# Bias rows in three row groups, one partial sum of squares, the newest past key's value row broadcast once, new gaps in differential attention, and merge tokens loaded elsewhere

## Chip, cores and metric

One Trainium2 chip, all 8 of its cores. Each core computes the output for its own 128 tokens (and reads all 1024). The time is that of the slowest core, in microseconds (us) on the device.

## What is computed

One decoder layer and a final norm, on x of 1024 tokens by 1024 features, all in float32. Cut to what matters here:

```
h = rmsnorm(x); (hq, hf, hi, hg, sq, sk, sv, dq, dk, dv, gates) = split(h @ w_in)
y_a = hgrn2(hq, hf, hi, hg) @ w_hgrn_out        # gated recurrence, 4 heads of 128
y_b = stick_breaking(sq, sk, sv) @ w_sb_out     # 8 heads of 64
y_c = diff_attention(dq, dk, dv) @ w_diff_out   # 4 heads, two maps each, T5 bias by distance
x = x + (sigmoid(g_a) y_a + sigmoid(g_b) y_b + sigmoid(g_c) y_c) @ w_out
x = x + (silu(conv3(rmsnorm(x) @ w_up).gate) * conv3(...).val) @ w_down
return rmsnorm(x)
```

rmsnorm divides by the root of the mean of squares over the 1024 features. In the recurrence a core needs, for its 128 own tokens, the state that all earlier tokens leave: a sum over past keys of key times value, each with a decay. In differential attention the bias of a query and a key is a table entry, chosen by their distance (32 buckets).

## The kernel before

Each core holds its own tokens first and the past ones behind them in falling order, in 8 chunks of 128 tokens. Features lie on the partitions. Weights come in units of 128x1024 (512 KB), 150 of them, in a fixed order (`UNITS`), through a ring of 30 slots: `raw` (9), `raw_w` (8), `raw_k` (8), `raw_v` (1), `raw_a` (4). The later ones lie in space that other tensors leave: `raw_v` is in use once the differential attention is over. `make_places` gives each unit its slot and the step at which its load is issued; all loads are issued by the sync engine (SP), in order, and one that waits holds all behind it.

The work of all engines follows one list of steps, `ORDER`, that `make_order` (L266) writes: mostly `mm` steps, one product of eight (or four) of a group, and between them, at hand-set places, steps of other kinds. Each engine walks the list and does its share of a step, with semaphores for what comes from another. So an engine's program order is the list's, and a step that waits holds all that stands behind it. TensorE (PE) writes four groups in turn into banks 0 to 3; a group begins only when the bank's last content was evacuated. Banks 4 to 7 belong to the other steps. Products with past tokens are made in three passes of a high and a low part (L467 to L469), those with the own tokens in plain float32 (L1547).

The stages and the names that the change touches:

- Start. Chunks are loaded (`load_x`, L722), and SP's first issues (L763 to L771) are x(0), small, units 0 and 1, x(1), units 2 and 3, x(2) to x(4). For each chunk q: ScalarE (ACT) squares it (step `sq`), VectorE (DVE) adds eight tiles to four and four to two (step `add`, L1424, L1426), PE sums the `PARTIAL` = 2 tiles over the partitions with a matmul each against ones (step `sum`, L1701; for chunks 0 and 1 also `column`, L1692), ACT makes the inverse root, DVE multiplies (L1459), ACT and DVE write high and low part (`hT`, L1465). The value products of a chunk wait for its low part.
- Bias rows (step `rows`, L1708). The table (32 buckets) times a 0/1 matrix `hot` of 32 x 1280 gives the bias by distance for 4 heads, in three matmuls of 512, 512 and 256 columns into banks 5, 6 and 7. DVE adds a mask (L1446), and the rows go to DRAM.
- Recurrence. For each head u, step `hg_turn` (L1710): PE turns the key of the newest past token, a column of `k128`, into a row (L1717, bank 7), which ACT copies (`krow`), then transposes the 7 past tiles of keys (L1722) as soon as ACT has them (`hg_x`). Step `hg_state` (L1724): PE sums key times value over 7 tiles (L1732), and adds the newest key's part apart, a product with one row on the contracted side (L1735). DVE joins the two (L1472).
- Differential attention, between the gate products and the branch products. Per head u: `da_logits` for two halves of the keys (PE L1814, six matmuls on 64 rows each; DVE adds the bias and takes the maximum, L1517, and the second half's matmuls wait until DVE has read the first from banks 4 and 5), ACT's exp, `da_comb` (DVE, L1404 to L1409, gives the weights), `da_turn` (PE transposes them, L1824), `da_pv` (PE L1835). The list `da` (L378 to L384) has pairs of a number and a step; the step's place is the sum of the numbers of the pairs ahead of it (L391), scaled to the products there are:

```
da += [(6, ("da_logits", u, 0)), (5, ("da_logits", u, 1)), (5, ("da_exp", u)), (6, ("da_pv", u - 1)),
       (9, ("da_comb", u)), (14, ("da_turn", u))]
run(work, [(DA_FIRST + sum(gap for gap, _ in da[:i]) * (len(work) - DA_FIRST - DA_REST) // length, step)
           for i, (_, step) in enumerate(da)])
```

  GpSimd adds a causal pad to each head's bias rows (L844) once they are there. DVE also copies each finished gate (L1219), in list order.
- Merge and MLP. At step `x_own`, after the last value product, SP loads the own tokens `x_own`, the taps `conv` and `final_w` (L811 to L813). DVE adds `x_own` to the products of w_out (L1227), and waits for both. Then the norm (L1842), a start of the output sums (L1846), and the MLP: 22 times two up groups and one down product. The first four up groups are interleaved (`together=BANKS`), part by part, as DVE writes the normed tiles (L1531). ACT and DVE evacuate an up group in three steps (L986, L1300, L1303).

## Time and profile before

| | us |
|---|---|
| median of 3 runs | 615.9 (615.31 to 632.78) |
| profiled execution | 613.83 |
| its span, slowest core (5) | 611.9 |
| spans of the cores | 607.8 to 611.9 |
| PE matmul busy | 593.5 (97%) |
| PE weight load busy | 526.7 (86%) |
| DVE / ACT / GpSimd busy | 267.8 / 226.3 / 171.3 |
| DMA traffic | 89.36 MB, mean 146 GB/s, up to 335 GB/s |

A time is the device time of the slowest core. The span goes from a core's first to its last instruction; the 1.9 us between span and execution lie around it. Starts in the trace are measured, ends of matmuls are modelled, so "busy" can cover a short wait.

### The profile page before, as it was taken

The page shows a single profiled execution, that of the slowest core. Times are in us where ns is not written, and L with a number is a line of the kernel's source. Part 1 is how long each engine was busy: PE and PEld are TensorE (multiplying, and loading weights), DVE is VectorE, ACT ScalarE, POOL GpSimd, SP SyncE. Part 2 cuts the span into 40 slices and gives each one's busy share as a digit, 9 for nine tenths or more (in the row PEclk, how much of TensorE's full clock was granted, in tenths as well). Part 3 has the DMA queues.
Part 4 walks back from the last instruction along what each step waited for, and adds up shares of the span by engine and source line. Part 5 has one row for each costly group of instructions (what it writes and reads, how often), then busy time and mean ns, then how long its engine had stood idle before and what let it go on. Part 6 is the DMA issues. An engine that isn't in the chain of part 4 may idle for free.

```text
span 611.9 us, 10139 instructions; the slowest of 8 cores (607.8 to 611.9 us)
## 1 busy us (share of the span) xinstructions
PE 593.5 (97%) x4034; PEld 526.7 (86%) x4034; DVE 267.8 (44%) x519; ACT 226.3 (37%) x453; POOL 171.3 (28%) x141
## 2 busy tenths in 40 slices
PE   4999999999999999999999999999999899999996
PEld 4978787888889778789999888798899899999995
DVE  4786214445554078666400111245533225444443
ACT  4664135442222165555511111122450225444445
POOL 0000263221004575554143000401100302444443
PEclk9999999999999999999999999999999999999999
DMA  8395165111001342001010324997689999999000
GB/s 241 103 304 169 36 187 191 35 35 35 0 1 35 105 139 70 35 34 35 2 70 12 128 85 134 266 287 230 211 259 328 335 315 335 334 319 336 28 2 34
DMA packets 25869, 89.36 MB, mean 146 GB/s; under 512 B 2984, under 2 KB 4136, under 8 KB 25824
## 3 DMA queue, kind: packets, MB, share of 16 engines
q1 hardware_dynamic: 25824, 88.73, 45.8%
q8 instruction: 32, 0.52, 0.4%
q14 instruction: 13, 0.11, 0.1%
HBM read 88.18 MB, written 0.54 MB: 145 GB/s over the span
## 4 chain that ended last, share of the span: by engine, by line
PE 90%; DMA 4%; DVE 3%; ACT 1%; issue 1%; SPq 0%; DVEq 0%; ACTq 0%
PE ps L1547 26%; PE ps L467 16%; PE ps L469 16%; PE ps L468 16%; PE ps L1556 3%; DMA conv<-in_conv 2%; PE ps L1645 2%; PE ps L1814 1%; DMA raw<-in_weights 1%; PE ps L1653 1%; PE ps L1732 1%; PE ps L1758 1%; PE ps L1665 1%; PE ps L1835 1%; PE ps L1701 1%
## 5 line engine op out<-in xcount | busy, mean ns | idle before, releaser
L467 PE MATMUL ps<-W,hT 128*128 128x256 f32 (+1 forms) x256 | 85.7, 335 | 0.3 <-DVE hT L1465 0.3
L468 PE MATMUL ps<-W,hT 128*128 128x256 f32 (+1 forms) x256 | 83.2, 325 | 0.0
L469 PE MATMUL ps<-W,hT 128*128 128x256 f32 (+1 forms) x256 | 83.0, 324 | 0.0
L467 PE MATMUL ps<-hT,W 128*128 128x512 f32 x192 | 77.3, 403 | 0.0
L469 PE MATMUL ps<-hT,W 128*128 128x512 f32 x192 | 76.1, 396 | 0.0
L468 PE MATMUL ps<-hT,W 128*128 128x512 f32 x192 | 76.0, 396 | 0.0
L828 POOL TENSOR_SCALAR W<-raw 128x1024 fp32r<-128x1024 f32 x20 | 21.5, 1075 | 183.5 <-PE ps L469 183.5
L1547 PEld LDWEIGHTS ps<-h_own,raw 128*128 128x128 f32 x480 | 56.2, 190 | 3.8 <-issue 3.1
L1547 PE MATMUL ps<-h_own,raw 128*128 128x130 f32 x480 | 58.1, 276 | 0.0
L467 PEld LDWEIGHTS ps<-W,hT 128*128 128x128 f32 x256 | 48.6, 190 | 4.9 <-issue 1.4
L469 PEld LDWEIGHTS ps<-W,hT 128*128 128x128 f32 x256 | 48.8, 190 | 4.1
L468 PEld LDWEIGHTS ps<-W,hT 128*128 128x128 f32 x256 | 48.6, 190 | 3.4 <-issue 0.2
L838 POOL TENSOR_TENSOR W<-raw,W 128x1024 fp32r<-128x1024 f32 x20 | 48.2, 2412 | 1.7
L469 PEld LDWEIGHTS ps<-hT,W 128*128 128x128 f32 x192 | 36.1, 188 | 8.8
L467 PEld LDWEIGHTS ps<-hT,W 128*128 128x128 f32 x192 | 36.1, 188 | 8.1
L468 PEld LDWEIGHTS ps<-hT,W 128*128 128x128 f32 x192 | 36.2, 189 | 7.7
L1300 DVE SCALAR_TENSOR_TENSOR c<-ps,conv,c 128x128 f32<-128x128 f32 x44 | 15.4, 350 | 52.4 <-ACT c L986 52.4
L986 ACT ACTIVATE c<-ps,conv 128x128 f32<-128x128 f32 x44 | 20.1, 460 | 41.8 <-PE ps L1547 41.6
L1207 DVE TENSOR_TENSOR k<-ps,k 128x512 fp32r<-128x512 f32 x8 | 5.5, 692 | 66.9 <-ACT k L942 66.9
L838 POOL TENSOR_TENSOR W_late<-raw,W_late 128x1024 fp32r<-128x1024 f32 x8 | 18.9, 2358 | 43.9 <-ACT W_late L909 43.9
L1547 PE MATMUL ps<-h,raw_w 128*128 128x130 f32 x208 | 26.0, 275 | 0.7 <-DVE c L1303 0.7
L1547 PEld LDWEIGHTS ps<-h,raw_w 128*128 128x128 f32 x208 | 24.8, 190 | 1.2 <-DVE c L1303 0.8
(260 smaller groups left out, 1130.3 us busy)
## 6 DMA issues: line engine op xcount, KB each, us to landing
raw<-in_weights SPq DMA_DIRECT2D x82, 512.0 KB, 8.5
raw_w<-in_weights SPq DMA_DIRECT2D x35, 512.0 KB, 13.7
raw_k<-in_weights SPq DMA_DIRECT2D x23, 512.0 KB, 15.4
xr<-in_x SPq DMA_DIRECT2D x8, 512.0 KB, 8.9
raw_a<-in_weights SPq DMA_DIRECT2D x8, 512.0 KB, 16.4
da_bias<-bias_rows SPq DMA_DIRECT2D x4, 448.0 KB, 9.3
raw_v<-in_weights SPq DMA_DIRECT2D x2, 512.0 KB, 16.2
x_own<-in_x_own SPq DMA_DIRECT2D x1, 520.0 KB, 13.0
```

The source lines that it names most:

```text
L467: eng.matmul(out, a_hi, b_hi, start=start, stop=False, skip_group_check=True)
L468: eng.matmul(out, a_hi, b_lo, start=False, stop=False, skip_group_check=True)
L469: return eng.matmul(out, a_lo, b_hi, start=False, stop=stop, skip_group_check=True)
L828: return pool.tensor_scalar(out_ap, in_ap, 1.0, 0.0, ALU.mult, ALU.add)
L838: pool.tensor_tensor(ring(n, 1), raw_of(SPLITS[n]), f32(ring(n, 0)), ALU.subtract).then_inc(s["lo_pool"], 1)
L986: act.activation(c[:, f % C_SLOTS, i], bank(g % BANKS)[:, OWN], ACT.Identity, bias=taps[:, 3:4], scale=taps[:, 2:3]).then_inc(s["c0_ok"], 1)
L1300: dve.scalar_tensor_tensor(out=ci, in0=ps_g[:, 1:1 + P], scalar=taps[:, 1:2], in1=ci, op0=ALU.mult, op1=ALU.add).then_inc(s["c1_ok"], 1)
L1547: return pe.matmul(bank(g % BANKS)[:, 0:NQ], raw_of(n)[:, kt], moving, start=first, stop=last, skip_group_check=True)
L1556: return pe.matmul(bank(g % BANKS)[:, cols], x_of(q)[:, k], raw_of(unit)[:, k], start=k == 0, stop=k == KT - 1, skip_group_check=True)
L1645: mm = pe.matmul(bank(4 + h)[:, NQ * n:NQ * (n + 1)], k_sb[rows, u % 2, key_rows(j)], q_sb[rows, u % 2], start=True, stop=True, skip_group ...
L1653: mm = pe.matmul(later, masks[:, 1 if i % NB == 0 else 3], sp_hl[:, i % NS, part], start=False, stop=False, skip_group_check=True)
L1665: mm = pe.matmul(later, masks[:, (0, 2, 2, 2, 4)[b]], sp_hl[:, i % NS, part], start=b == 0 and part == 0, stop=b == NB - 1 and part == 1, ...
```

## The change

- `rows`: `hot` is cut into three parts of 427 columns, which lie on partitions 0 to 31, 32 to 63 and 64 to 95, each with its own copy of the table. The three matmuls have 427, 427 and 426 columns.
- `add` and `sum`: for chunks 2 to 7 DVE adds the last two tiles too, and PE makes one matmul in place of two.
- Recurrence: in the first `hg_turn` PE makes one matmul of the newest past token's value row (512 values) against a row of ones, so that it stands on all partitions of bank 6; ACT copies it (`vrow`). Per head ACT scales 128 of its columns by `k128` into `S128`, and DVE adds the rest to that. L1717 and L1735 are gone.
- `da`: other numbers.
- SP: unit 2 is issued ahead of x(1); `x_own` and `conv` are loaded at `da_load`, behind the first two loads of bias rows, into space of their own; `raw_v` gets a second slot, and with it later units other slots.
- MLP: the first four up groups are interleaved two by two.

```diff
-PARTIAL = 2
+def partials(q):
+    return 2 if q < 2 else 1
+ROW_PART = -(-ROW // ROW_GROUPS)
-RAW_SLOTS, W_RAW, K_RAW, V_RAW, A_RAW = 9, 8, 8, 1, 4
+RAW_SLOTS, W_RAW, K_RAW, V_RAW, A_RAW = 9, 8, 8, 2, 4
@@ make_order
-        da += [(6, ("da_logits", u, 0)), (5, ("da_logits", u, 1)), (5, ("da_exp", u)), (6, ("da_pv", u - 1)),
-               (9, ("da_comb", u)), (14, ("da_turn", u))]
+        da += [(5, ("da_logits", u, 0)), (5, ("da_logits", u, 1)), (4, ("da_exp", u)), (5, ("da_pv", u - 1)),
+               (8, ("da_comb", u)), (18, ("da_turn", u))]
...
-    run(parts_of(*sequence[:BANKS], together=BANKS))
+    run(parts_of(*sequence[:BANKS], together=2))
@@ sync
             load_unit(1)
+            load_unit(2)
             load_x(1)
-            load_unit(2)
             load_unit(3)
...
                     load_bias(0)
                     load_bias(1)
+                    sp.dma_start(x_own[:], dram["x_own"]).then_inc(s["x_own_in"], 16)
+                    sp.dma_start(conv[:], dram["conv"]).then_inc(s["x_own_in"], 16)
...
                 elif kind == "x_own":
                     sp.wait_ge(s["da_pv"], HEADS)
-                    sp.dma_start(x_own[:], dram["x_own"]).then_inc(s["x_own_in"], 16)
-                    sp.dma_start(conv[:], dram["conv"]).then_inc(s["x_own_in"], 16)
@@ scalar
-                    act.wait_ge(s["krow_ps"], u + 1)
-                    at_least(act, s["state_ps"], u)
-                    act.activation(krow[:], bank(7)[0:1, 0:P], ACT.Copy).then_inc(s["krow_ok"], 1)
+                    if u == 0:
+                        act.wait_ge(s["vrow_ps"], 1)
+                        act.activation(vrow[:], bank(6), ACT.Copy).then_inc(s["vrow_ok"], 1)
+                        act.wait_ge(s["vrow_ok"], 1)
+                    act.wait_ge(s["tiny_ok"], 2 * u + 2)
+                    act.activation(S128[:, u], vrow[:, P * u:P * (u + 1)], ACT.Identity, scale=k128[:, u:u + 1]).then_inc(s["newest_ok"], 1)
@@ vector
-                    dve.tensor_tensor(squares[:, 0:PARTIAL], squares[:, 0:PARTIAL], squares[:, PARTIAL:2 * PARTIAL],
-                                      ALU.add).then_inc(s["sq_sum_ok"], 1)
+                    two = dve.tensor_tensor(squares[:, 0:2], squares[:, 0:2], squares[:, 2:4], ALU.add)
...
+                        dve.tensor_tensor(squares[:, 0], squares[:, 0], squares[:, 1], ALU.add).then_inc(s["sq_sum_ok"], 1)
...
-                    dve.scalar_tensor_tensor(out=S128[:, u], in0=S129[:], scalar=f128[:, u:u + 1], in1=bank(6)[:, P:2 * P],
+                    dve.wait_ge(s["newest_ok"], u + 1)
+                    dve.scalar_tensor_tensor(out=S128[:, u], in0=S129[:], scalar=f128[:, u:u + 1], in1=S128[:, u],
@@ tensor
-                        pe.matmul(bank(5 + i)[0:HEADS, 0:cols.stop - cols.start], hot[:, ROW:ROW + HEADS], hot[:, cols],
+                        rows, count = slice(BUCKETS * i, BUCKETS * (i + 1)), min(ROW - ROW_PART * i, ROW_PART)
+                        pe.matmul(bank(5 + i)[0:HEADS, 0:count], hot[rows, ROW_PART:ROW_PART + HEADS], hot[rows, 0:count],
...
-                    pe.wait_ge(s["tiny_ok"], 2 * u + 2)
-                    at_least(pe, s["krow_ok"], u)
-                    pe.matmul(bank(7)[0:1, 0:P], k128[:, u:u + 1], ident[:], start=True, stop=True,
-                              skip_group_check=True).then_inc(s["krow_ps"], 1)
+                        out_wait(pe, g_of("V", HG, RIGHT, 1))
+                        pe.matmul(bank(6), ones[0:1, :], v_plain[0:1, 1, 0], start=True, stop=True).then_inc(s["vrow_ps"], 1)
...
-                    pe.wait_ge(s["krow_ok"], u + 1)
-                    pe.matmul(bank(6)[:, P:2 * P], krow[:], v_plain[0:1, 1, 0, cols], start=True, stop=True,
-                              skip_group_check=True).then_inc(s["state_ps"], 1)
```

What this does to PE's order shows at two places. The first is differential attention, from the transposes of head 0 (`ident,da_lg`) to those of head 1; between them are the two halves of head 1's logits (`k,da_q`), head 0's value product (`da_wT,v_plain`) and gate products (`h_own` with a weight tile). Before:

```order
L1824 MATMUL ps<-ident,da_lg 128x128 x8
L1547 MATMUL ps<-h_own,raw_w 128x130 x16
L1814 MATMUL ps<-k,da_q 128x512 x6
L1547 MATMUL ps<-h_own,raw_w 128x130 x5
L1814 MATMUL ps<-k,da_q 128x512 x6
L1547 MATMUL ps<-h_own,raw_w 128x130 x9
L1835 MATMUL ps<-da_wT,v_plain 128x130 x8
L1547 MATMUL ps<-h_own,raw_w 128x130 x4
L1547 MATMUL ps<-h_own,raw 128x130 x10
L1824 MATMUL ps<-ident,da_lg 128x128 x8
```

With the change (L1836, L1562, L1826 and L1847 are the same lines under new numbers):

```order
L1836 MATMUL ps<-ident,da_lg 128x128 x8
L1562 MATMUL ps<-h_own,raw_w 128x130 x19
L1826 MATMUL ps<-k,da_q 128x512 x6
L1562 MATMUL ps<-h_own,raw_w 128x130 x4
L1826 MATMUL ps<-k,da_q 128x512 x6
L1562 MATMUL ps<-h_own,raw_w 128x130 x8
L1847 MATMUL ps<-da_wT,v_plain 128x130 x8
L1562 MATMUL ps<-h_own,raw_w 128x130 x4
L1562 MATMUL ps<-h_own,raw 128x130 x8
L1836 MATMUL ps<-ident,da_lg 128x128 x8
```

There are three more gate products ahead of the logits and fewer behind them: 8 + 4 + 8 in place of 9 + 4 + 10 between the second half and the transposes, and 4 in place of 5 between the halves.

The second place is the start of the MLP: the norm's sum (`sq2`), the first part of the output sums (`x2`), and the first up products (`h2`; ps0 holds banks 0 and 1, ps1 banks 2 and 3). Before:

```order
L1842 MATMUL ps2<-sq2,ones 128x130 x8
L1846 MATMUL ps3<-ident,x2 128x128 x8
L1547 MATMUL ps0<-h2,raw_k 128x130 x2
L1547 MATMUL ps1<-h2,raw 128x130
L1547 MATMUL ps1<-h2,raw_w 128x130
```

With the change:

```order
L1854 MATMUL ps2<-sq2,ones 128x130 x8
L1858 MATMUL ps3<-ident,x2 128x128 x8
L1562 MATMUL ps0<-h2,raw_k 128x130 x16
L1562 MATMUL ps1<-h2,raw 128x130
L1562 MATMUL ps1<-h2,raw_w 128x130
```

Before, the products of ps0 and ps1 take turns, two and two; now all 16 of the first pair come before the second pair's.

## Rows read from the trace of the kernel before

**Rows 1.** Spans and granted TensorE clock of two of the cores.
```profile
core 1: 610.9 us, clock 1.000
...
core 5: 611.9 us, clock 1.000
```

**Rows 2.** Waits of TensorE on core 5 (us in total, times, longest).
```profile
PE ps L1547 <- DVE x L1227: 1.8, 1, 1.8
PE ps L1824 <- DVE da_lg L1409: 1.2, 3, 0.7
PE ps L1547 <- DVE c L1303: 0.7, 1, 0.7
...
PE ps L467 <- DVE hT L1465: 0.3, 1, 0.3
```

**Rows 3.** Waits of TensorE on core 1.
```profile
PE ps L1547 <- DVE x L1227: 1.0, 1, 1.0
PE ps L1824 <- DVE da_lg L1409: 0.8, 3, 0.4
```

**Rows 4.** Chain that ended last, core 5: start, us, what.
```profile
35.42 0.46 PE ps L1701 x4
...
61.11 2.24 PE ps L1708 x6
...
214.82 0.67 PE ps L1645 x8
...
512.69 3.58 PE ps L1547 x32
```

**Rows 5.** TensorE, 8 to 41 us, in order of time: start, us, what [idle before <- releaser].
```profile
8.54 3.78 PE L1556 MATMUL ps<-raw,xr 128*128 128x128 f32 x16 [8.54 <-DMA raw<-in_weights]
...
13.82 3.86 PE L1556 MATMUL ps<-raw,xr 128*128 128x128 f32 x32
...
40.37 0.47 PE L467 MATMUL ps<-W,hT 128*128 128x512 f32 x1 [0.30 <-DVE hT L1465]
```

**Rows 6.** VectorE in the same stretch.
```profile
34.53 0.42 DVE L1426 TENSOR_TENSOR sq<-sq 128x256 f32<-128x256 f32 x1
```

**Rows 7.** TensorE, the first two heads of the recurrence.
```profile
100.92 0.98 PE L1722 MATMUL ps<-ident,hg_e 128*128 128x128 f32 x7 [0.36 <-ACT hg_e L961]
...
109.01 0.48 PE L1735 MATMUL ps<-v_plain,hg_krow 1*128 1x128 f32 x2
109.43 0.50 PE L467 MATMUL ps<-hT,W 128*128 128x512 f32 x1
...
115.67 0.38 PE L1717 MATMUL ps<-ident,hg_k 128*1 128x128 f32 x2
115.98 0.99 PE L1722 MATMUL ps<-ident,hg_e 128*128 128x128 f32 x7
```

**Rows 8.** TensorE, differential attention, heads 1 and 3.
```profile
412.32 1.39 PE L1547 MATMUL ps<-h_own,raw_w 128*128 128x130 f32 x10
413.80 0.95 PE L1814 MATMUL ps<-k,da_q 64*128 64x512 f32 x6
...
419.48 2.40 PE L1547 MATMUL ps<-h_own,raw 128*128 128x130 f32 x20
422.29 1.09 PE L1824 MATMUL ps<-ident,da_lg 128*128 128x128 f32 x8 [0.40 <-DVE da_lg L1409]
...
451.54 1.09 PE L1824 MATMUL ps<-ident,da_lg 128*128 128x128 f32 x8 [0.17 <-DVE da_lg L1409]
```

**Rows 9.** VectorE in the same stretch.
```profile
413.05 0.69 DVE L1517 CUSTOM_DVE_ANT_0 da_lg<-ps,da_bias 128x512 f32<-128x512 f32 x1
...
419.68 0.29 DVE L1219 COPY sig<-ps 128x130 f32<-128x130 f32 x1 [2.58 <-PE ps L1547]
...
430.94 1.30 DVE L1396 TENSOR_TENSOR small<-small 128x2 f32<-128x2 f32 x1
```

**Rows 10.** GpSimd in the same stretch.
```profile
430.13 2.08 POOL L844 TENSOR_TENSOR da_bias<-da_bias,da_pad 128x896 f32<-128x896 f32 x1 [11.08 <-DMA da_bias<-bias_rows]
```

More of the change, by code:

```diff
@@ L613, in program @@
         raw_k = sb(region_b, "raw_k", [P, K_RAW, KT, P])
+        x_own = sb(region_b, "x_own", [P, KT, NQ])
+        conv = sb(region_b, "conv", [P, 2 * FT, 4])
         region_b.close()
-        x_own = sb(region_b, "x_own", [P, KT, NQ])
         x2 = sb(region_b, "x2", [P, KT, NQ])
@@ L1442, in _ @@
                     dve.tensor_scalar(da_onorm, da_onorm, 1.0 - LAM_INIT, None, ALU.mult)
[L1443 to L1444 removed]
+                    for i in range(ROW_GROUPS):
+                        cols = slice(ROW_PART * i, min(ROW, ROW_PART * (i + 1)))
                         dve.wait_ge(s["row_ps"], i + 1)
@@ L1690, in _ @@
                     pe.wait_ge(s["sq_sum_ok"], q + 1)
-                    for i in range(PARTIAL):
-                        mm = pe.matmul(bank(6 + q)[:, 0:1], sq[:, q, i], ones[:, 0:1], start=i == 0, stop=i == PARTIAL - 1,
+                    for i in range(partials(q)):
+                        mm = pe.matmul(bank(6 + q)[:, 0:1], sq[:, q, i], ones[:, 0:1], start=i == 0, stop=i == partials(q) - 1,
                                        skip_group_check=True)
@@ L1699, in _ @@
                     at_least(pe, s["ln_ok"], q - 1)
-                    for i in range(PARTIAL):
-                        mm = pe.matmul(bank(4 + q % 2)[:, 0:CHUNK], ones[:], sq[:, q % 2, i], start=i == 0, stop=i == PARTIAL - 1)
+                    for i in range(partials(q)):
+                        mm = pe.matmul(bank(4 + q % 2)[:, 0:CHUNK], ones[:], sq[:, q % 2, i], start=i == 0, stop=i == partials(q) - 1)
                     mm.then_inc(s["ss_ok"], 1)
@@ L1908 @@
                             np.zeros((P, 1), np.float32), const.pop("sel")], axis=1)
-    const["hot"] = np.concatenate([const["hot"], a["rel_bias"]], axis=1)
+    hot = np.pad(const["hot"], ((0, 0), (0, ROW_GROUPS * ROW_PART - ROW)))
+    const["hot"] = np.concatenate([np.concatenate([part, a["rel_bias"]], axis=1) for part in np.split(hot, ROW_GROUPS, axis=1)])
     shared = {
```

34 lines of the change are left out of this document (19 added, 15 removed).

## Prediction

> **What bounds the kernel now.** Read the spans of the cores first [rows 1]: core 5 is the slowest with 611.9 us, and the page gives its TensorE (PE) 593.5 us of work, 97% of the span. No other engine is above 44%. So the time is PE's instructions plus PE's pauses, and an edit counts only if it takes an instruction out of PE's row or changes a pause. Next, PE's waits [rows 2]: apart from the 8.5 us before the first weights there are 1.8 us before a merge product (for x_own, which lands late), 1.2 us in three waits for the attention weights, 0.7 us at the start of the MLP, and 0.3 us for a normed chunk. Core 1 has 1.0 us instead of 1.8 us and 0.8 us instead of 1.2 us [rows 3]. As the slowest core is timed, a wait that only some cores have is worth less than its 1.8 us. A last point on reading: ends of matmuls are modelled in the trace, so I take distances between starts. In the chain of waits a plain own-row product (two records) costs 3.58 us / 16 = 0.224 us [rows 4]; call that one product.
>
> **The change, part by part (us of PE's row on core 5).**
>
> *Bias rows.* Before, three matmuls of 512, 512 and 256 columns, one after another: 2.24 us [rows 4]. After, 427 columns each, on rows 0 to 31, 32 to 63 and 64 to 95. Evidence that row groups overlap: four 64-row products of 130 columns take 0.67 us in the stick-breaking logits [rows 4], where four full ones would take 4 x 0.224 = 0.90 and two pairs 0.45; so pairs do overlap, with some 0.2 us of overhead. Three groups at once: 427 of 1,280 columns of 2.24 = 0.75, plus a share of that overhead, 0.13: 0.88 us. Gain 1.36 us; bounds: 0 (no overlap, same columns) and 1.5. In the Trainium skill, TensorE: Matmul & The Clock Gate (Why this matters for your kernels) has four groups of 32 rows run 3.07 times as fast as one after another. At that efficiency, an estimate from the page's figure, three groups would be 2.3 times as fast: 0.97 us, a gain of 1.27. The 0.67 us agrees in kind: the pairs overlap and fall short of half.
>
> *One partial sum from chunk 2 on.* Six chunks lose one matmul of two; the pair costs 0.46 us [rows 4], so one is 0.23 and six are 1.4 us on paper. VectorE (DVE) gets six more adds of 128x128. For chunks 2 to 4 I count nothing: there PE already waits 0.3 us for chunk 4 [rows 2, 5], and the chain behind it runs through DVE. The add for chunk 4 ended at 34.95 us [rows 6] and its sum is at 35.42 in the chain [rows 4]; DVE now has two further adds before that point, some 0.25 to 0.3 us each (the 256-column one takes 0.42), so this sum starts about 0.3 us later, and is 0.23 us shorter. Net +0.1. Chunks 5 to 7 keep their 3 x 0.22 = 0.65. Gain 0.55 us; bounds -0.3 and 1.4.
>
> *Value row once.* Each head loses the key-row transpose, 115.98 - 115.67 = 0.31 us, and the one-row product, 109.43 - 109.01 = 0.42 us [rows 7]. Heads 1 to 3 gain 3 x 0.31, all four gain 0.42: 2.6 us. At head 0 the 512-column broadcast comes in. The transposes there started at 100.92 after 0.36 us of idle time; without the 0.31 us PE would be at the place at 100.2, and the broadcast (four times 128 columns, 4 x 0.21, plus 0.2) holds it until 101.25. Cost 0.33. Gain 2.3 us; bounds 1.1 (columns alone: 8 x 0.224 less 4 x 0.224, at head 0 half hidden before) and 2.7. ScalarE (ACT) copies 512 columns once and scales a 128x128 tile per head in place of a copy of one row. That puts head 0's copy of the transposes some 0.8 us later; the product that needs it comes 5 us behind, so it is hidden.
>
> *Merge tokens and taps loaded earlier.* x_own and conv now go out behind the second bias row load, at 382 us instead of 469. Nothing waits for them any more: gain 1.8 us on core 5, 1.0 on core 1 [rows 2, 3]. What they are put ahead of are nine weight loads. PE reaches the first of those tiles (raw, 419.48, [rows 8]) more than 30 us later, so 1.9 us of traffic (0.6 MB at 330 GB/s by the page's highest slices) stays covered. If that cover were gone it would cost those 1.9 us. The space that comes free is a second late weight slot; every MLP tile is already loaded tens of us ahead, so 0.
>
> *First four up groups in pairs.* Before, all four banks fill together and the fifth group waits 0.7 us for bank 0's taps [rows 2]. In pairs, bank 0 is complete 16 products (3.6 us) before. Gain 0.7 us. The normed tiles are now wanted every two products (0.45 us) and DVE makes one in under 0.3.
>
> *The table of gaps in differential attention.* In this list a number is the gap behind its step, so 14 to 18 behind the transposes, with less behind logits, exp, value product and combination, brings the transposes nearer to the logits that they depend on. The two orders shown above say so: between the end of head 1's second logits and its transposes PE had 9 + 4 + 10 = 23 own-row products beside the value product, and has 8 + 4 + 8 = 20. Heads 2 and 3 also lose three. Three products are 0.67 us less cover. What is waited for hardly comes earlier: DVE starts the combination behind a gate copy that itself waits for PE (419.68, [rows 9]), and that copy stands one product (0.22 us) nearer in head 1 and where it was in heads 2 and 3. Head 1's wait goes from 0.40 [rows 8] to 0.40 + 0.67 - 0.22 = 0.85 us, head 3's from 0.17 [rows 8] to 0.84. Head 2's is the rest of the 1.2, so 0.67, and holds a stall of DVE (below); on core 1 it is the rest of 0.8, about 0.2, and grows to 0.85, which I take for core 5 too. Sum 2.5 us against 1.2: 1.3 us lost. Second, first and second logits of a head are now four products apart, not five (head 3: five, not six). PE cannot go faster there: 413.80 - 412.32 = 1.48 us passes for five products worth 1.12 [rows 8], because DVE still reads the banks (0.69 us for each half, [rows 9]). The product that is taken away is paid again elsewhere: 0.22 + 0.22 + 0.16 = 0.6. Together 1.9 us lost; on core 1, whose waits were shorter, 2.4. Bounds: 0 (the waits stay as they were) and 3.5, if DVE is held again as at 430.94, where a 128x2 maximum took 1.30 us until GpSimd's 2.08 us bias add was over [rows 9, 10].
> The order puts head 2's logits some two products later against that add, which itself waits for a transfer, so the value holds no such stall.
> In the Trainium skill, SBUF — State Buffer (SBUF: two separate sides) says that a DVE operation with two SBUF inputs and a GpSimd one that reads SBUF exclude each other for a whole instruction. The 1.30 us agrees. By that rule the second wait would be up to 1.1 us longer wherever the two meet, and the sum -3.4 for -4.5.
>
> **Sum.** Core 5: -1.36 - 0.55 - 2.3 - 1.8 - 0.7 + 1.9 = -4.8, so 607.1. Core 1: 610.9 - 4.9 - 1.0 + 2.4 = 607.4. The slowest core goes from 611.9 to 607.4: -4.5 us. The profiled execution took 613.83 us, so its like would take 609.3. The median of the runs before is 615.9, 2.1 us above the profiled one; on that scale 611.4 us.
>
> **The rivals.**
> *A. The gaps cost nothing* (or help). For: the waits before differ from core to core (0.8 to 1.2), so the chain has play. Against: the count of products. Then -4.5 - 2.2 = -6.7: 609.2 us.
> *B. Narrow products do not get cheaper.* The row groups run one after another and the one-row products were only columns. For: no matmul of 32 rows runs beside another in this trace. Against: the 0.67 us pairs. Loses 1.36 + 1.2: 614.0 us.
> *C. The change does not do what it is called.* "Transposes later" would be +3 products of cover; the order shows less. If the named effect came, the three waits would go too, 1.0 us more than in A: -7.7, 608.2 us.
> *D. Slower: the second chunk of x arrives behind the third weight tile.* Place: the start. The first eight products take 3.78 us for 16 records and the next sixteen 3.86 us for 32 [rows 5]: PE runs at half its pace for its first 5 us, though the profile grants 1.00 throughout. If x(1), now 1.6 us later or more, makes PE stand at the second sum (17.5 us), a new stretch at half pace could follow: 3.0 us standing and 2.6 us for a stretch of 5.3 us at half pace are 5.6 us, more than the 4.5 won: 617.0 us. It decides from 4.5 us. Against: the square of x(1) had more than 3 us to spare before that sum, and PE's later pauses (1.8 us) bring no slower pace.
>
> **How the numbers follow.** My forecast 55%, A 15%, B 17%, C 5%, D 4%, the rest is spread. Likeliest: 611.4 us. The range holds B and A: 608 to 616.5, its upper end with 2 us for the scatter of a median. 2%, about what a measurement tells from no change, is 12.3 us here; no case reaches it on the fast side, and on the slow one only D with more on top. Faster 0.01, within 0.97, slower 0.02.
>
> **What would show it.** Right: the three row products start within 0.1 us of each other and the group takes under 1.0 us; no wait for x_own or for the taps at the fifth up group; the transposes of heads 1 to 3 each wait 0.6 to 1.1 us; the first transposes of the recurrence start some 0.3 us later against the end of the gates. Wrong: waits before these transposes below 0.4 us (A, C); 2 us for the bias rows (B); a pause of PE between 15 and 25 us (D), or one before a gate group near 420 us.

## The result

The changed kernel took 633.47 us in the median of 9 executions (629.26 to 650.96); before, run beside it, 616.35 us (10 executions, 614.45 to 675.32). On record stands a ratio of 1.029, 95% interval 1.027 to 1.032: slower by more than 2%, where 611.4 us (608 to 616.5) was forecast with a chance of 0.02 for slower.

In 13 of the 14 executions of the changed kernel on record (the nine of the median are among the 13) one or more pairs of cores (0 and 1, 2 and 3, 4 and 5, 6 and 7) had a mean granted TensorE clock of 0.905 to 0.952, and the ratio sets such executions against the shorter ones of before. Of before only the times are on record here: 4 of its 10 took 632.78 to 675.32 us, the others 614.45 to 616.79; I take the four for the same case. The remaining execution of the changed kernel took 611.44 us. The profiled one, 629.26 us, shows both kinds of core. Its spans and granted clocks, where [rows 1] had 611.9 us on core 5:

```profile
core 0: 607.9 us, clock 1.000
...
core 3: 605.7 us, clock 1.000
...
core 5: 608.6 us, clock 0.998
core 6: 627.3 us, clock 0.948
core 7: 624.5 us, clock 0.952
```

Six cores are at 605.7 to 608.6 us, where the forecast had 607.4 for the slowest. Two are 16 to 20 us longer. The work of PE in stretches on core 6 and then on core 5 of the same execution (stretch in us, its length, busy us and instructions of each engine, granted clock, DMA share, GB/s):

```profile
16.00:20.00 4.00, 4.00 (x36) 4.00 (x35) 4.00 (x5) 3.94 (x8) 0.00 (x0) 0.90 0.87 289
20.00:170.00 150.00, 150.00 (x747) 130.33 (x746) 70.21 (x102) 55.40 (x102) 28.54 (x21) 0.81 0.32 103
170.00:185.00 15.00, 15.00 (x78) 13.15 (x78) 8.51 (x16) 4.14 (x10) 0.00 (x0) 0.90 0.01 1
185.00:600.00 415.00, 410.60 (x2971) 371.45 (x2970) 169.29 (x370) 143.50 (x298) 131.84 (x111) 1.00 0.52 165
...
20.00:170.00 150.00, 148.43 (x829) 125.19 (x829) 81.11 (x123) 60.19 (x115) 28.65 (x21) 1.00 0.35 103
```

From 18 us on, core 6 is granted 0.81 of full speed, for 160 us, and 1.00 again afterwards. In 150 us it gets through 747 matmuls where core 5 gets through 829. At the first logits of head 1 of differential attention it is 16.9 us behind core 5 (425.29 and 408.37 us), with waits up to there that are at most 0.1 us longer. Another 1.6 us come from a short stretch at half clock at 438 us, behind a wait of 1.98 us; such stretches are read below.

The waits of PE on core 5, against [rows 2] (us in total, times, longest), without the 8.8 us before the first weights and one of 0.2 us:

```profile
PE ps L1836 <- DVE da_lg L1418: 3.7, 3, 2.0
PE ps L1755 <- DVE hg_S L1487: 0.9, 3, 0.3
PE ps L1680 <- POOL sb_sp L886: 0.8, 1, 0.8
PE ps L1826 <- DVE small L1532: 0.6, 2, 0.3
PE ps L1716 <- issue: 0.4, 1, 0.4
PE ps L473 <- DVE hT L1479: 0.3, 1, 0.3
```

The waits for x_own (1.8 us) and for the taps (0.7 us) are gone. Those before the transposes of differential attention (L1824 before, L1836 now) have grown from 1.2 to 3.7 us, those before its logits (L1826) are visible now, and the recurrence has three new ones at its halo products (L1755: two matmul rows that apply a head's state to the own tokens). The 0.8 us for GpSimd (L1680, in stick-breaking) is a wait that comes and goes from core to core: 0.2 us on core 1 before, none on core 1 now.

Where the change acts earlier, PE of core 5, in order of time, against [rows 4, 5, 7]:

```profile
21.84 0.39 PE L1716 MATMUL ps<-sq,ones 128*128 128x128 f32 x2
22.07 4.18 PE L1571 MATMUL ps<-raw,xr 128*128 128x128 f32 x36
...
34.74 0.46 PE L1716 MATMUL ps<-sq,ones 128*128 128x128 f32 x2 [0.37 <-issue]
...
59.66 0.89 PE L1723 MATMUL ps<-hot 32*4 32x427 f32 x6
60.48 0.50 PE L473 MATMUL ps<-W,hT 128*128 128x512 f32 x1
...
104.87 1.72 PE L1746 MATMUL ps<-v_plain,hg_xT 128*128 128x128 f32 x14
106.35 0.48 PE L473 MATMUL ps<-hT,W 128*128 128x512 f32 x1
...
111.85 0.38 PE L1755 MATMUL ps<-oT,hg_S 128*128 128x1 f32 x2 [0.34 <-DVE hg_S L1487]
...
112.32 0.47 PE L473 MATMUL ps<-hT,W 128*128 128x512 f32 x1
```

Read it by starts. The bias rows take 60.48 - 59.66 = 0.82 us (2.24 before, [rows 4]; by starts 63.27 - 61.04 = 2.23). A sum for chunk 2 takes 0.23 us. The value products of a head of the recurrence take 106.35 - 104.87 = 1.48 us, where before it was 107.36 to 109.43, 2.07 us. But the halo products of head 0, 0.59 us before (114.21 to 114.80, from the start of the product ahead of them to the one behind), now take 1.21 us with their wait (111.11 to 112.32).

### The profile page after: what moved, and what is told of

It is laid out like the page before. It is cut to its first block, busy times and chain, and to the rows that moved or that the text cites. A ratio compares the mean times of both kernels' runs of the same rounds, so it can differ in the third digit from the quotient of the medians.

```text
span 627.3 us, 10093 instructions; the slowest of 8 cores (605.7 to 627.3 us)
## 1 busy us (share of the span) xinstructions
PE 608.6 (97%) x4008; PEld 545.2 (87%) x4008; DVE 269.9 (43%) x525; ACT 226.7 (36%) x454; POOL 171.2 (27%) x141
## 4 chain that ended last, share of the span: by engine, by line
PE 95%; DVE 2%; DMA 1%; issue 1%; ACT 1%; SPq 0%; ACTq 0%
PE ps L1562 29%; PE ps L473 17%; PE ps L475 17%; PE ps L474 17%; PE ps L1571 3%; PE ps L1660 2%; PE ps L1746 1%; PE ps L1826 1%; DMA raw<-in_weights 1%; PE ps L1668 1%; PE ps L1770 1%; PE ps L1680 1%; PE ps L1847 1%; PE ps L1836 1%; PE ps L1735 1%
## 5 line engine op out<-in xcount | busy, mean ns | idle before, releaser
L473 PE MATMUL ps<-W,hT 128*128 128x256 f32 (+1 forms) x256 | 88.9, 347 | 0.0
L474 PE MATMUL ps<-W,hT 128*128 128x256 f32 (+1 forms) x256 | 86.2, 337 | 0.0
L475 PE MATMUL ps<-W,hT 128*128 128x256 f32 (+1 forms) x256 | 86.0, 336 | 0.0
L473 PE MATMUL ps<-hT,W 128*128 128x512 f32 x192 | 79.8, 416 | 0.0
L475 PE MATMUL ps<-hT,W 128*128 128x512 f32 x192 | 78.5, 409 | 0.0
L474 PE MATMUL ps<-hT,W 128*128 128x512 f32 x192 | 78.5, 409 | 0.0
L1562 PEld LDWEIGHTS ps<-h_own,raw 128*128 128x128 f32 x480 | 60.5, 203 | 3.8 <-issue 3.1
L1562 PE MATMUL ps<-h_own,raw 128*128 128x130 f32 x480 | 62.2, 289 | 0.0
L473 PEld LDWEIGHTS ps<-W,hT 128*128 128x128 f32 x256 | 51.1, 200 | 4.6 <-issue 1.4
L475 PEld LDWEIGHTS ps<-W,hT 128*128 128x128 f32 x256 | 51.2, 200 | 4.1
L474 PEld LDWEIGHTS ps<-W,hT 128*128 128x128 f32 x256 | 51.0, 199 | 3.5 <-issue 0.3
L475 PEld LDWEIGHTS ps<-hT,W 128*128 128x128 f32 x192 | 38.1, 199 | 8.6
L473 PEld LDWEIGHTS ps<-hT,W 128*128 128x128 f32 x192 | 38.2, 199 | 7.7
L474 PEld LDWEIGHTS ps<-hT,W 128*128 128x128 f32 x192 | 38.2, 199 | 7.5
L1562 PE MATMUL ps<-h,raw_w 128*128 128x130 f32 x224 | 27.7, 275 | 0.0
L1571 PE MATMUL ps<-raw,xr 128*128 128x128 f32 x128 | 18.9, 317 | 8.9 <-DMA raw<-in_weights 8.9
L1562 PEld LDWEIGHTS ps<-h,raw_w 128*128 128x128 f32 x224 | 26.8, 191 | 0.6
```

The lines of the kernel that those rows point to most:

```text
L473: eng.matmul(out, a_hi, b_hi, start=start, stop=False, skip_group_check=True)
L474: eng.matmul(out, a_hi, b_lo, start=False, stop=False, skip_group_check=True)
L475: return eng.matmul(out, a_lo, b_hi, start=False, stop=stop, skip_group_check=True)
L1562: return pe.matmul(bank(g % BANKS)[:, 0:NQ], raw_of(n)[:, kt], moving, start=first, stop=last, skip_group_check=True)
L1571: return pe.matmul(bank(g % BANKS)[:, cols], x_of(q)[:, k], raw_of(unit)[:, k], start=k == 0, stop=k == KT - 1, skip_group_check=True)
```

## The experiments

Two questions were open: what made the granted clock fall, and what each part of the change is worth where it didn't. Four further occasions, each on another chip and each with its own runs of before on that chip. Times are medians; "fallen" counts the executions in which a pair of cores or more had a mean granted clock below 0.98, and "undisturbed" is the median of the others. Kernels of different occasions are best compared by their ratios to before, whose undisturbed median was 0.5 us higher in the first; in occasion 3 before has one undisturbed execution, and no ratio is given.

```
kernel                                        us   fallen  undisturbed  ratio to before, 95%
occasion 1: before                        615.38   1 of 17   615.4
  e1  before, third weight unit first     614.30   0 of 12   614.3     0.9986 0.9972-0.9999
  e2  after, x(1) first again             611.78   1 of 6    611.5     0.9940 0.9917-0.9963
  e3  e2 with the old gaps                608.46   1 of 6    608.5     0.9881 0.9860-0.9902
  e4  after, two partial sums             611.55   2 of 7    611.1     0.9930 0.9910-0.9950
occasion 2: before                        615.01   3 of 17   614.9
  e5  after, unedited                     610.97   0 of 6    611.0     0.9936 0.9919-0.9953
  e6  after, old gaps                     624.57   4 of 7    607.5     0.9880 0.9861-0.9899
  e7  before, start order + single sums   616.93   6 of 13   614.7     0.9995 0.9979-1.0012
  e8  e3, four up units together          629.94   4 of 7    608.7     0.9898 0.9874-0.9922
occasion 3: before                        635.50  10 of 11   614.9
  e9  after, unedited                     628.72   4 of 6    611.4
  e10 e3, halo products later             628.27   7 of 8    606.8
  e11 e3, key rows again                  627.53   4 of 7    609.7
  e12 e3, x_own loaded late again         614.63   2 of 6    614.6
occasion 4: before                        616.79   7 of 17   614.9
  e13 after, unedited                     627.16   5 of 7    610.4     0.9914 0.9881-0.9947
  e14 before, new gaps                    625.75   7 of 14   615.7     1.0016 0.9994-1.0038
  e15 e10, transposes truly later         605.21   0 of 4    605.2     0.9829 0.9807-0.9851
  e16 e15, third weight unit first        604.95   3 of 7    604.7     0.9821 0.9799-0.9842
```

**What makes the clock fall.** In the profile on record the fall begins at 18 us. Of the change only the order of the first loads lies ahead of that, and the single sums begin right behind. My first theory was that the load order does it.

```
e1, on before:
-            load_x(1)
             load_unit(2)
+            load_x(1)
e2, on after: the same edit backwards
e3, on e2:
-    ... (10, ("da_comb", 0)), (21, ("da_turn", 0))]
+    ... (10, ("da_comb", 0)), (18, ("da_turn", 0))]
-        da += [(5, logits 0), (5, logits 1), (4, exp), (5, pv), (8, comb), (18, turn)]
+        da += [(6, logits 0), (5, logits 1), (5, exp), (6, pv), (9, comb), (14, turn)]
e4, on after:
-    return 2 if q < 2 else 1
+    return 2
```

> The kernel before, with one edit: unit 2 is issued ahead of x(1). Theory T (the start order makes a pair of cores fall to a granted clock of 0.81 at some 17.5 us): the executions look like those of the changed kernel, at least 8 of 10 with one or more pairs of cores at a mean clock of 0.95, and 627 to 636 us for them; ratio to the kernel before 1.02 to 1.03. Rival R (something else in the change, the DMA of the bias table or what comes later, does it): low clocks as often as in the kernel before, 3 or 4 of 10, ratio 1.00 within 0.4%. An execution in which all cores stay at 1.00 takes 614 to 617 us by both.

> The changed kernel, with x(1) issued ahead of unit 2 again, all other edits kept. Theory T: low clocks as seldom as in the kernel before (under half of the executions), the others at 609 to 612 us, ratio 0.992 to 0.997. Rival R: still nine of ten executions with a pair of cores at 0.95 and 627 to 634 us, ratio 1.02 to 1.03.

> As the last one, and the old numbers in the list of differential attention. My theory of the gaps: the waits of TensorE before the weights' transposes, 3.2 to 3.7 us in the changed kernel, go back to 0.7 to 1.6 us and some 0.6 us between the halves of the logits come back too, so executions with all cores at 1.00 take 606 to 609 us, 2 to 3 us less than with the new gaps. Rival (the waits only move): the same 609 to 612 us.

> The changed kernel with two partial sums for every chunk, the new start order kept. Theory T: low clocks as often as in the changed kernel, since both orders of work are the same until 21 us; ratio 1.02 to 1.03. Rival P (the third addition per chunk on VectorE, or the shorter sums, tip the clock): low clocks in under half of the executions, ratio near 1.00. On cores at 1.00 the spans grow by 0.3 to 0.8 us against the changed kernel, for 3 to 6 matmuls of 0.22 us.

The theory failed: e1 had no fallen pair in 12 executions, and a time a little under before's. e4, with the changed start order, came to 611.1 us in five of seven. So either the load order and the sums act only together, or the fall does not belong to the kernel.

> The changed kernel, unedited, on the chip and the occasion of this call. In its first measurement, 13 of its 14 executions had one or more pairs of cores (0/1, 2/3, 4/5 or 6/7) at a mean granted clock of about 0.95 with spans of 624 to 632 us; before had such a pair in 4 of 10. The two edits tried since in the other call (start order back, partial sums back) had it in 1 of 6 and 2 of 7, with before at 1 of 17. Theory D (the fall of the granted clock belongs to the occasion: chip and moment, and the changed kernel is no likelier to see it than before is): here fewer than half of the executions have a pair at 0.95, and their share is like that of before in this call; the median is 611 to 612.5 us, 3 to 4 us under before. Theory C (start order and single partial sum together draw the fall): a pair at 0.95 in at least 7 of 10, median 627 to 634 us, while before stays at 614 to 617.

> After with the gap numbers of differential attention as before; the third weight unit still ahead of x(1), the single partial sums as in after. Where no pair of cores is at 0.95: 608 to 609 us by the theory that the new gaps cost PE 3.3 us at its waits for the weighted sums (they showed 3.7 us on core 5 with the new gaps), against 611 to 612 if start order and gaps were one effect. Theory C: pairs at 0.95 in most executions, as e5, since the granted clock falls at 17.5 us, long before the gaps matter; theory D: as few as before has in this call.

> Before with two parts of the change alone: the third weight unit ahead of x(1), and the single partial sum for chunks 2 to 7. These are the only parts that act ahead of the moment at which the granted clock fell (17.5 us). Theory C: pairs of cores at 0.95 in most executions, 630 to 636 us. Theory D: no more of them than before has in this call, and a time of 613 to 615 us (the sums give 0.5, the start order 0.5 to 1).

e5 shows that the kernel's code alone does not make the fall: the very kernel that had a fallen pair in 13 of 14 executions had none in 6, while before beside it had 3 of 17. Its ratio is 0.9936 (0.9919 to 0.9953). e7 met both theories' numbers in part (6 of 13), but e5, which has both suspects, had none. In e7's profile the fall is in another place. Core 0, columns as above:

```profile
380.00:400.00 20.00, 20.00 (x167) 15.73 (x166) 7.45 (x25) 2.67 (x7) 6.76 (x5) 1.00 0.95 271
400.00:420.00 20.00, 20.00 (x155) 18.82 (x155) 7.48 (x23) 5.39 (x11) 2.79 (x4) 0.87 0.84 258
420.00:560.00 140.00, 139.48 (x988) 134.73 (x988) 49.82 (x142) 44.13 (x83) 23.89 (x13) 0.81 0.90 281
560.00:580.00 20.00, 20.00 (x151) 19.11 (x150) 8.52 (x23) 9.14 (x19) 9.43 (x4) 0.95 0.82 244
```

The same 0.81 for about the same time, but from 406 us on (0.86 in the stretch of 405 to 410 us): nothing that the kernel does at 18 us is needed for it. And e14 below, which has neither the new start nor the single sums, falls at 18 us like the kernel on record. Its core 6:

```profile
16.00:20.00 4.00, 4.00 (x35) 4.00 (x34) 3.70 (x5) 3.24 (x7) 0.00 (x0) 0.88 0.95 306
20.00:170.00 150.00, 150.00 (x744) 128.24 (x743) 65.03 (x90) 52.39 (x97) 28.56 (x21) 0.81 0.35 103
```

So neither of the two edits that act ahead of the fall is needed for a fall at that place. The changed kernel on two more occasions:

> The changed kernel, unedited, a third time. So far: 13 of 14 executions with a pair of cores at a mean granted clock near 0.95 on the first occasion (before: 4 of 10), 0 of 6 on the second (before: 3 of 17). Theory D (the fall of the granted clock belongs to the occasion, not to the change): their share is within what before shows in this call, median 610.5 to 612 us wherever it is under half. Theory C2 (the change raises the chance of a fall, though it does not fix it): clearly more of them than before in this call, say at least 3 of 6 against at most 3 of 17.

> The changed kernel, unedited, a fourth time, on whichever chip this call gets. Executions with a pair of cores at a mean granted clock near 0.95, changed kernel against before: 13 of 14 against 4 of 10, 0 of 6 against 3 of 17, 4 of 6 against 10 of 11. Theory D (the share belongs to the occasion): again a share near that of before in this call, and where no pair fell 610 to 612.5 us. Theory C2 (the change raises the share): clearly above that of before.

Changed kernel against before, occasion by occasion: 13 of 14 against 4 of 10, 0 of 6 against 3 of 17, 4 of 6 against 10 of 11, 5 of 7 against 7 of 17. These are the first measurement and occasions 2 to 4. In occasion 3, before itself has a median of 635.50 us. So the share differs between occasions more than anything else shown here. If kernel and share were unrelated within an occasion, the four occasions would give 9.9 + 0.8 + 4.9 + 3.5 = 19.1 fallen executions of the changed kernel (each the total share times its executions); there were 22. An excess of that size or more has a chance of 0.11. But the first measurement by itself (13 of 14 against 4 of 10) would be a chance of 0.01, and in occasion 2 the edited kernels e6 to e8 had 14 of 27 where before and e5 had 3 of 23. Whether the kernel changes the share, or only the moment at which each was run, stays open.

**The gaps of differential attention.** e3 against e2 gives 3.1 us (undisturbed), e6 against e5 3.5 us, by one table of numbers. The forecast was 1.9 us on core 5 and 2.4 on core 1. Where it goes, on core 5 of the changed kernel: VectorE, GpSimd and PE around head 1's combination, against [rows 8 to 10]:

```profile
413.11 2.01 DVE L1405 TENSOR_TENSOR small<-small 128x2 f32<-128x2 f32 x1
...
418.89 1.29 DVE L1418 SCALAR_TENSOR_TENSOR da_lg<-da_lg,small 128x1024 f32<-128x1024 f32 x1
```
```profile
413.01 2.09 POOL L850 TENSOR_TENSOR da_bias<-da_bias,da_pad 128x896 f32<-128x896 f32 x1 [12.26 <-DMA da_bias<-bias_rows]
```
```profile
420.23 1.09 PE L1836 MATMUL ps<-ident,da_lg 128*128 128x128 f32 x8 [2.05 <-DVE da_lg L1418]
421.16 3.75 PE L1562 MATMUL ps<-h_own,raw 128*128 128x130 f32 x32
424.83 0.96 PE L1826 MATMUL ps<-k,da_q 64*128 64x512 f32 x6
...
427.20 0.97 PE L1826 MATMUL ps<-k,da_q 64*128 64x512 f32 x6 [0.32 <-DVE small L1532]
...
435.47 1.09 PE L1836 MATMUL ps<-ident,da_lg 128*128 128x128 f32 x8 [0.84 <-DVE da_lg L1418]
```

The maximum of two numbers per row takes 2.01 us, because it starts 0.10 us behind GpSimd's bias add and ends when that ends; undisturbed (head 2) the same row has 0.16 us. That is 1.85 us more. On core 1 the add had started earlier, the maximum took 0.76 us, and all three heads waited 0.85 us: the value without a stall, as heads 2 and 3 of core 5 have it, so the first 0.6 us of a stall are covered. On core 5 the rest comes out at the transposes, 2.05 instead of 0.85 us. The stall itself is not the table's doing: e3, with the old gaps, has 1.57 us at the same place on core 5, but waits only 0.9 us for it, with three products more of cover.

In some executions a wait of this size costs twice. Core 5 of e5 waited 1.90 us at the same place:

```profile
419.76 1.66 PE L1836 MATMUL ps<-ident,da_lg 128*128 128x128 f32 x8 [1.90 <-DVE da_lg L1418]
421.22 4.87 PE L1562 MATMUL ps<-h_own,raw 128*128 128x130 f32 x32
426.02 0.96 PE L1826 MATMUL ps<-k,da_q 64*128 64x512 f32 x6
```
```profile
416.00:420.00 4.00, 2.10 (x19) 1.00 0.50 182
420.00:422.00 2.00, 2.00 (x12) 0.53 0.86 294
422.00:424.00 2.00, 2.00 (x13) 0.61 0.86 202
424.00:426.00 2.00, 2.00 (x19) 1.00 0.26 65
```

The granted clock (after the busy PE time of each stretch) falls to half, the 1.2 GHz level, behind a stretch in which PE worked 2.10 of 4 us. From the transposes to the next logits it is 426.02 - 419.76 = 6.26 us, where the run above has 424.83 - 420.23 = 4.60: 1.66 us more. Core 6 of the kernel on record has the same behind its 1.98 us (clock 0.50 from 438 to 440 us), core 5 beside it, with 2.05 us, has not.

> Before with the new gap numbers of differential attention alone. Forecast on record: 1.9 us lost on core 5, 2.4 on core 1, so 617.5 against 615. From the later runs (after 610.97 against 607.5 with the old gaps): 3.3 us, so 618.3; waits before the transposes of 2.5 us (no stall of VectorE behind GpSimd's bias add) to 3.7 us (with it), and the one before head 1's up to 2 us on cores where the add meets the 128x2 maximum. Rival: before's own waits for x_own hide it, since that product waits for a load and not for TensorE: then some of it is absorbed, 616.

```
e14, on before: the two lines of the gap table as in the change, nothing else
```

In the kernel before, the same table costs 0.8 us (615.7 against 614.9, the undisturbed median of before on that occasion; ratio 1.0016, 0.9994 to 1.0038, which includes no loss at all). My number failed and the rival held: the waits before the transposes are there (2.5 us on every core), but the wait for x_own behind them has shrunk from 1.8 to 0 on core 5 and from 1.0 to 0.2 on core 1. What is lost at the transposes is mostly won back there, on these two cores. It is not so on all: core 4, the longest undisturbed one of e14's profile (615.1 us), has 1.0 us where it had none in before.

**x_own.** The other side of the same thing:

> The kernel of e3 with the loads of x_own and of the taps back behind the last value product of differential attention. My forecast: their early load gives 1.8 us on a core like core 5, 1.0 us on one like core 1, so 609.5 to 610.3 here, with a wait of 1.0 to 1.8 us before the merge product. Rival, from e1, where core 5 waited 0.3 us and core 1 not at all for x_own in a kernel that still loads it late: the wait was mostly chance, and the time stays at 608.5 to 609.

```
e12, on e3: the DMAs of x_own and conv move from the "da_load" step back to "x_own"
```

614.6 us against 608.5: the early load is worth 6.1 us by the medians, not 1.8, and neither theory had that. Of e12's four undisturbed executions three took 614.6 us and one 612.20; the profile is of that last one, so it can show 3.7 us of the 6.1, and the rest has no trace. Core 1 of it, waits of PE, then PE in order of time, then stretches:

```profile
PE ps L1562 <- DVE x L1236: 3.4, 1, 3.4
```
```profile
482.48 9.08 PE L1562 MATMUL ps<-m,raw_k 128*128 128x130 f32 x64 [3.45 <-DVE x L1236]
491.39 1.95 PE L1854 MATMUL ps<-sq,ones 128*128 128x130 f32 x16
```
```profile
470.00:475.00 5.00, 5.00 (x47) 5.00 (x47) 1.87 (x5) 1.61 (x2) 0.58 (x1) 1.00 1.00 349
475.00:480.00 5.00, 4.03 (x37) 3.84 (x35) 0.00 (x0) 1.33 (x2) 4.09 (x2) 1.00 0.98 309
480.00:485.00 5.00, 2.52 (x13) 2.52 (x14) 0.89 (x4) 1.14 (x5) 2.34 (x1) 0.78 0.98 339
```

The DMA engines are full (0.98 to 1.00) in every stretch. x_own was issued at 465.1 us and landed 14.6 us later, at 479.7; VectorE, which waits for the taps behind it too, began at 482.1, released by the taps, and PE went on at 482.48. In before, core 1 came to the same products 4.0 us later (479.32 against 475.29) and went on 1.6 us later (484.10): 2.4 of its 4.0 us are handed back. Core 5 handed back 0.2 of 2.8 us. Over all cores the transfer of x_own took 12.5 to 14.6 us where it took 11.0 to 13.4 in before, and PE waited 0.9 to 3.4 us where it had waited 0 to 1.9. Behind core 1's wait the granted clock drops too (0.78 in the last stretch), 491.39 - 482.48 = 8.91 us against 7.27 on core 5, another 1.64; core 6, after 2.9 us, has the same (0.71), while core 7, after 3.2 us, has not. With the early load PE passes this place without waiting.

**The recurrence.**

> The kernel of e3 (after, x(1) ahead of the third weight unit, old gaps in differential attention; 608.46 us) with the recurrence's two halo products of heads 0 to 2 three gate products later. In every trace of the changed program TensorE waits 0.3 us there three times (L1755, for VectorE's L1487), waits that before did not have: the one-row product that is gone was cover for the chain ScalarE copy, VectorE sum. Theory H: the three waits (0.9 us, and the half rate behind each, 0.1 to 0.2 us) go; 1.0 to 1.5 us less, 607.0 to 607.5. Rival: the heads' chain through VectorE's scans sets the pace, and the wait comes back before the transposes (L1735) that stand right behind it now: 608.5, same as e3.

> The kernel of e3 with the value row part undone: per head again a transpose of the key row and a one-row product, no broadcast. My forecast gave this part 2.3 us of TensorE's time: 610.8. Theory H gives it less, because the two instructions had also been cover for the chain that the halo products wait for: 2.3 - 3 x 0.5 = 0.8, so 609.3, and the three waits at the halo products (0.9 us in e3) are gone.

```
e10, on e3:
-            [(3, ("hg_state", u - 2)), (10, ("hg_halo", u - 2))] ...
+            [(3, ("hg_state", u - 2)), (11, ("hg_halo", u - 2))] ...
-        [(3, ("hg_state", 2)), (20, ("hg_halo", 2)), (20, ("hg_turn", 3))] ...
+        [(3, ("hg_state", 2)), (23, ("hg_halo", 2)), (23, ("hg_turn", 3))] ...
e11, on e3: vrow and its broadcast out, krow, its transpose and its product back
```

e10: the three waits are gone and its one undisturbed execution took 606.75 us, a little under theory H's 607.0 to 607.5, though one execution is thin. e11: 609.7 us, nearer to H's 609.3 than to the forecast's 610.8, and no wait at the halo products. Why the gain is smaller than forecast is seen on ScalarE and VectorE of the changed kernel, core 5:

```profile
110.09 0.31 ACT L966 ACTIVATE hg_key<-hg_e 128x128 f32<-128x128 f32 x1 [3.33 <-DVE hg_e L1275]
110.31 0.94 ACT L967 ACTIVATE hg_e<-hg_e 128x896 f32<-128x896 f32 x1
111.15 0.26 ACT L1123 ACTIVATE hg_S<-ps 128x128 f32<-128x128 f32 x1
```
```profile
111.44 0.35 DVE L1487 SCALAR_TENSOR_TENSOR hg_S<-hg_S,hg_f 128x128 f32<-128x128 f32 x1 [1.38 <-ACT hg_S L1123]
```

The copy of the state stands on ScalarE behind the next head's keys and exponentials, and these wait for VectorE's scans. Its time does not move when PE drops two instructions, so the halo products find the state 0.34 us late.

**The rest.**

> After with x(1) ahead of the third weight unit again, the old gaps, and the first four up units of the feed-forward tail run all four together as before. Measures the one term: e3, the same with pairs, was 608.46. My forecast gave the pairs 0.7 us (the wait of products h,raw_w for the tap products, 0.7 us in before and none in after): so 609.2, and that wait is back at 0.7. Rival: other work takes the place of the wait, and the time stays at 608.5. On the clock: C says no pairs at 0.95 (start order as before), D says as before in this call.

e8 has the 0.7 us wait for the taps back. Its undisturbed median is 0.3 us above e3's, its ratio 0.0017 (1.0 us) above; the forecast's 0.7 lies between, and the intervals overlap. e4 against after of another occasion (611.1 against 611.0 undisturbed, ratios 0.9930 and 0.9936): the single sums are worth nothing that can be measured so.

> The kernel of e10 (x(1) first, old gaps, halo products later; 606.75 us in the one execution without a fallen pair) with the transposes of every head of differential attention three products later and all else of that list in place (12 behind the combination, 11 behind the transposes). That is what the change is called. Theory: the three waits before the transposes (1.3 to 1.8 us in e10) shrink to at most 0.6, so about 1 us less, 605.7. Rival: the wait moves to the next logits or to the value product, which the weights reach later, and nothing is won: 606.7.

> e15 with the third weight unit ahead of x(1), as in after. By e6 against e3 (607.5 against 608.5) and e1 against before (614.3 against 615.4) this start is worth 0.5 to 1 us: 605.0. Rival: two starts are the same within the scatter of the first landing (8.1 to 9.5 us), as e2 (611.8) and after (611.0) overlap: 605.7.

```
e15, on e10:
-    ... (10, ("da_comb", 0)), (18, ("da_turn", 0))]      (9, comb), (14, turn)
+    ... (13, ("da_comb", 0)), (15, ("da_turn", 0))]      (12, comb), (11, turn)
e16, on e15: load_unit(2) ahead of load_x(1)
```

e15 is what the change is called, three products more between combination and transposes, and it is the fastest kernel together with e16: 0.9829 (0.9807 to 0.9851) of before, 5.2 us under the changed kernel beside it. That holds e10's 1.7 us at the halo products too, and the old gaps. Its waits on core 5, all that are left but the first:

```profile
PE ps L1836 <- DVE da_lg L1418: 0.9, 1, 0.9
PE ps L1716 <- issue: 0.4, 1, 0.4
PE ps L473 <- DVE hT L1479: 0.3, 1, 0.3
PE ps L1668 <- DVE sb_zc L1393: 0.2, 1, 0.2
```

e16, with the other start, has 604.7 undisturbed, 0.5 us under e15. That is the low end of what its theory said (0.5 to 1 us), but the intervals overlap, so the load order's worth stays open between nothing and 1 us.

## Why the prediction was right or wrong

**The number on record: wrong.** The step that failed is the last of the sum, "on that scale 611.4 us", and the chances built on it: they take the granted clock as 1.00 on every core, as in the one profiled execution, and so put a fall of it at nothing without a reason. What came in its place is 0.81 on two or more cores for 160 us, which made their spans 16 to 25 us longer in eight of the nine executions of the median (in the ninth one pair has a mean of 0.906 and 41 us more). The only case above 616.5 us was rival D, a pause at the start that did not happen. Yet one of the three times before was 632.78 us, 2.7% over the other two, and the text passed it by. That was the sign that an execution of one and the same kernel can take 17 us longer. If some third of the executions do, a median over few of them can land among them, for either kernel. The range and the chance for slower should have held that. What makes the clock fall is not shown; that it also falls in the kernel before, and in e14 at the same place, is.

**Where no pair fell: the size was nearly right.** The undisturbed changed kernel took 611.44, 611.0, 611.4 and 610.4 us on four occasions, 3.5 to 4.5 us under before's undisturbed 614.9 to 615.2. The forecast was 4.5 under, and 611.4 us. But this sum agrees partly because its errors cancel:

- *Bias rows*: forecast 1.36 us, measured 2.23 - 0.82 = 1.41. The row groups do overlap (rival B fails).
- *One partial sum*: chunk 4's sum did start later, by 0.5 us where 0.3 was forecast (PE idle 0.37 us), and took back what chunks 2 and 3 gave (0.21 each). The 0.55 forecast can't be told from nothing (e4).
- *Value row*: forecast 2.3 us. Measured on PE, by starts of the products around each group: four value groups 4 x 0.59 = 2.4, three groups of transposes 0.45 + 0.45 + 0.34 = 1.2, head 0's broadcast -0.3 (forecast -0.33), together 3.3 us. Against it stand the halo products, 0.62 + 0.61 + 0.41 = 1.6 us, a term that was missing. Net 1.7; e11 says 1.2 by its time, 1.7 by its ratio to before.
- *x_own and taps*: the waits of 1.8 and 0.7 us went, as forecast. The worth of the early load was undersized: the late one would have taken a part of the other gains back (e12).
- *Gaps*: forecast 1.9 us lost, measured 3.1 to 3.5. The step "the value holds no such stall" failed. The stall of VectorE behind GpSimd's add, seen at 1.30 us in head 2 before, came in head 1 and became 2.01 us, near the whole add. The prediction had a price for that, up to 1.1 us more, and left it out of the sum; it came as 2.05 - 0.85 = 1.20 us on core 5. On core 1, without the stall, the loss is 2.5 + 0.6 us of waits against 0.7 in e3, so the 2.4 that was forecast there. The waits without a stall came out as forecast (0.85, 0.85, 0.85 on core 1), and so did the 0.6 us in front of the logits. The bound of 3.5 us held. Rival A (the gaps cost nothing) fails in the changed kernel; in the kernel before it comes near (e14).
- *Rival C* was right about the mechanism: the change's numbers do not put the transposes later against what they wait for, and numbers that do are worth 1.5 us over the old ones (e15 against e10's single undisturbed execution).
- *Rival D*: PE did not stand at the second sum, and the new start order alone came out at 0.9986 of before. It did not happen.
- *Start order*: counted as nothing; e1 shows 1 us, e16 0.5 us within its interval.

**The clock and the Trainium skill.** The rows show 0.81 granted to two cores of a die for 160 us, while the other two of that die (cores 4 and 5 of the profile on record) stayed at 0.998, and full clock again while all were still busy. The Trainium skill, TensorE: Matmul & The Clock Gate (Seeing it yourself), has a peak-current limiter that takes a whole die to 13/16 once three of its cores run dense matmuls, and holds it while the load lasts. The level agrees: 13/16 is 0.8125. The extent agrees in four executions: three of before on occasion 4 (697.23 to 699.39 us, all four cores of one die at a mean of 0.812 to 0.818) and one of e9 (692.36 us, 0.813 to 0.817). In most of the others with a fallen clock it was one pair (mean 0.95, so some 160 us of 600), and in more than half of all executions no core fell at all, under the same dense load. There the measurement decides. What triggers it was not found.

## What to carry to other kernels

Read the spread of the times before as part of the profile: one execution of three at +2.7% says that a median can jump by more than any edit is worth, and only cores with the same granted clock can be compared. A wait for a transfer in a stage where the DMA engines are full is more than a term of a sum: on some cores it handed back part of what was won ahead of it and hid part of what was lost (e12, e14), so remove it first and then price the rest. When an instruction is taken off the bounding engine, look for the next wait whose releaser does not move with it.

## What the runs showed of the hardware that was not expected

- A granted TensorE clock of 0.81 for 160 us on pairs of cores, beginning at 18 us in four profiles (the one on record, e6, e10, e14) and at 406 us in another (e7). It costs 16 to 25 us of 610, and the share of executions with a fallen clock went from 1 in 17 to 10 in 11 for one and the same kernel between occasions. In four executions it was a whole die for the whole time, at 692 to 699 us.
- A wait of PE of 1.9 to 2.0 us was followed by a stretch at half clock on some cores (core 5 of e5, core 6 on record; 1.6 to 1.7 us extra) and by none on others (core 5 on record, 2.05 us; core 7 of e12, 3.2 us).
- VectorE's 128x2 operation takes anything from 0.16 to 2.01 us, by how much of GpSimd's 2.09 us add is still ahead of it.
